# Buffer addresses, more places for split weights, fewer raw ones, and a new order of the gate and own-tile steps

### What is the reference?

```python
x = x + _mlstm_mixer(_rmsnorm(x, g0), ...)      # layer 0, both directions
x = x + _swiglu(_rmsnorm(x, f0), w_gu0, w_down0)
h = _rmsnorm(x, g1)                             # layer 1: GLA
q, k, v, r, a_f, a_b = split(h @ w_in)
lg = log_sigmoid(a @ w_a2 + b_a) / 16           # per direction
os_ = _rmsnorm(gla_scan(q, k, v, lg_f) + flip(gla_scan(flip(...), lg_b)), head_g)
x = x + (merge_heads(os_) * silu(r)) @ w_out
h = _rmsnorm(x, f1); g, u = split(h @ w_gu)     # d_ff = 2816
x = x + (silu(g) * u) @ w_down
return _rmsnorm(x, norm_final_g)
```

### What was edited?

Small tiles are moved to the front with a filler `edge`, so that the large ones begin at multiples of 2048 bytes; the rows of `v_hi` and `v_lo` grow from 258 to 272 floats, of which 258 are used. The split places become four from `AT_V1[0]` on and six from `S_OUT1` on; the raw ones from `S_DEEP` on become eight instead of ten. `rows_g` shares its memory with `ke`. Steps of TensorE, ScalarE and VectorE in the GLA stage and at the start of the second channel mixer change their order. The slots' reads in the mixer are one slot further ahead.

```diff
-NSIX, NDEEP = 6, 10
+NSIX, NDEEP = 6, 8
-W_AT = places(((0, (0, 1)), (S_Q1, (2, 1, 0)), (AT_V1[0], (3, 1, 0))))
+W_AT = places(((0, (0, 1)), (S_Q1, (2, 1, 0)), (AT_V1[0], (3, 1, 0, 5)), (S_OUT1, (4, 3, 1, 2, 0, 5))))
+EDGE = 72
+V_ROW = DV + 16
...
+        edge = sb("edge", [P, EDGE])      # after all small tiles, ahead of raw, w_hi, w_lo
...
-            v_hi, v_lo = [sb(n, [P, NH, TT, DV + 2], F32R, r) for n in ("v_hi", "v_lo")]
+            v_hi, v_lo = [sb(n, [P, NH, TT, V_ROW], F32R, r) for n in ("v_hi", "v_lo")]
...
-            raw_8_9 = [sb(f"raw{i}", [P, SLOT], F32, r) for i in (8, 9)]
+            w_hi_4, w_lo_4 = sb("w_hi4", [P, SLOT], F32R, r), sb("w_lo4", [P, SLOT], F32R, r)
...
+        rows_g = ke[:, 2:NH, :, :].rearrange("p h d n -> p (h d n)")
@@ TensorE
             by_feature(S_K1[1], [4, 5], h_of[2],
-                       between={2: [do(own_scores, 0), do(own_scores, 1)], 5: [do(all_scores, 0), do(all_scores, 1)]})
+                       between={3: [do(own_scores, 0)], 4: [do(own_scores, 1)], 6: [do(all_scores, 0)],
+                                7: [do(all_scores, 1)]})
...
             heads_output(1, 0)
+            turn_own(0, 0, y_tok)
             heads_output(1, 1)
-            turn_own(0, 0, y_tok)
...
-                by_token(S_OUT1 + i, half, [(4 + cb, own)], (own_hi, own_lo))
+                by_token(S_OUT1 + i, half, [(4 + cb, own)], (own_hi, own_lo),
+                         inside={1: do(turn_own, 1, 0, x_own)} if i == 3 else {})
...
-            turn_own(1, 0, x_own)
-            turn_own(1, 1, x_own)
...
-                        by_token(FFN1_AT["gu", p, half], half, [(1 + p % 2, own)], (own_hi, own_lo))
+                        by_token(FFN1_AT["gu", p, half], half, [(1 + p % 2, own)], (own_hi, own_lo),
+                                 inside={0: do(turn_own, 1, 1, x_own)} if p == half == 0 else {})
@@ ScalarE
             split(S_K1[1])
-            exponentials(0)
             act.wait_ge(slot_done, S_Q1 + 2)
             act.wait_ge(own_col_ready, 2)
             S.mul(sq[:, 0, :], bank[6][:, :], own_col[:, 1:2]).then_inc(q_taken, 1)
-            exponentials(1)
+            exponentials(0)
...
+                if c == 0:
+                    split(AT_R1[1])
                 if c == 2:
                     take_r(0)
+                    log_exp_table()
                 if c == 4:
-                    split(AT_R1[1])
+                    split(AT_R1[1] + 1)
+            split(S_OUT1)
+            split(S_OUT1 + 1)
+            own_heads(1)
+            split(S_OUT1 + 2)
+            own_high(0, 0)
+            split(S_OUT1 + 3)
+            silu_table()
+            take_r(1)
+            split(S_FFN1)
+            own_high(0, 1)
@@ VectorE
-            split(S_Q1 + 1)
             log_gates(0)
             log_gates(1)
+            split(S_Q1 + 1)
+            take_k(0)
             own_gates(0)
+            split(S_K1[1])
             sums(0)
             sums(1)
-            split(S_K1[1])
-            take_k(0)
...
             sums(2)
-            sums(3)
...
             scores_low(0)
             scores_low(1)
+            sums(3)
             take_k(1)
...
+            split(S_OUT1 + 2)
+            split(S_OUT1 + 3)
+            own_y(1)
+            own_gain(0, 1, C_HEAD[1])
+            own_low(0, 1)
+            split(S_FFN1)
+            residual(0, S_OUT1 + 3)
+            split_half(S_FFN1 + 1, 0)
+            own_gain(1, 0, C_GAIN[3])
+            residual(1, S_OUT1 + 4)
+            own_low(1, 0)
+            own_gain(1, 1, C_GAIN[3])
+            split_half(S_FFN1 + 1, 1)
+            own_low(1, 1)
```

More of the change, by code:

```diff
@@ L130, in sb @@
             return to.enter_context(nc.sbuf_tensor(name, shape, dt))
+        consts = sb("consts", [P, NCONST])
+        ident, ones = sb("ident", [P, P]), sb("ones", [P, P])
+        eps_col = sb("eps_col", [P, 1])
+        den = sb("den", [P, 2, 2])
+        picks, piv = sb("picks", [P, 2, P]), sb("piv", [P, NH, 2, 2])
+        rstd_col, own_col = sb("rstd_col", [P, 2, TT]), sb("own_col", [P, 2])
+        head_sq, head_rstd = sb("head_sq", [P, 2, TT]), sb("head_rstd", [P, 2, TT])
+        own_sq, own_rstd = sb("own_sq", [P, 3, 4]), sb("own_rstd", [P, 3, 4])
+        edge = sb("edge", [P, EDGE])
         raw = [sb(f"raw{i}", [P, SLOT]) for i in range(NRAW)]
@@ L135, in build @@
         w_lo = [sb(f"w_lo{i}", [P, SLOT], F32R) for i in range(2)]
-        consts = sb("consts", [P, NCONST])
-        ident, ones = sb("ident", [P, P]), sb("ones", [P, P])
-        eps_col = sb("eps_col", [P, 1])
         sq, sq_sum, rstd = sb("sq", [P, 2, T]), sb("sq_sum", [P, T]), sb("rstd", [P, T])
@@ L142, in build @@
         ht = sb("ht", [P, 2, T])
[L143 to L146, removed]
         with ExitStack() as r:
@@ L164, in build @@
             silu_0, prod_0 = sb("silu_0", [P, 2, T], F32, r), sb("prod_0", [P, 2, T], F32, r)
+        with ExitStack() as r:
+            w_hi_5 = sb("w_hi5", [P, SLOT], F32R, r)
         k_all, ke = sb("k_all", [P, NH, T]), sb("ke", [P, NH, 2, P])
@@ L201, in build @@
             rows_m = sb("rows_m", [100, T], F32R, r)
+            sel = sb("sel", [100, 36], F32R, r)
         with ExitStack() as r:
             a_lo = sb("a_lo", [P, FB, T], F32R, r)
+        with ExitStack() as r:
+            w_lo_5, g_final = sb("w_lo5", [P, SLOT], F32R, r), sb("g_final", [P, D], F32, r)
         lg, own_lg = sb("lg", [P, NH, 256 + T]), sb("own_lg", [P, 2, 2, P])
@@ L206, in build @@
             w_hi.append(sb("w_hi2", [P, SLOT], F32R, r))
-        with ExitStack() as r:
-            g_final = sb("g_final", [P, D], F32, r)
         g_hi = sb("g_hi", [P, KC, 2 * P], F32R)
         with ExitStack() as r:
-            raw_8_9 = [sb(f"raw{i}", [P, SLOT], F32, r) for i in (8, 9)]
+            w_hi_4, w_lo_4 = sb("w_hi4", [P, SLOT], F32R, r), sb("w_lo4", [P, SLOT], F32R, r)
         x_hi = sb("x_hi", [P, KC, TT, P], F32R)
[L213 to L216, removed]
+        raw += [sb(f"raw{i}", [P, SLOT]) for i in range(NRAW, NSIX)] + raw_6_7
+        rows_g = ke[:, 2:NH, :, :].rearrange("p h d n -> p (h d n)")
         with ExitStack() as r:
@@ L219, in build @@
         g_lo = sb("g_lo", [P, KC, 2 * P], F32R)
[L220 to L223, removed]
+        w_hi += [w_hi_3, w_hi_4, w_hi_5]
+        w_lo += [w_lo_3, w_lo_4, w_lo_5]
         a_sb = sq_sum[:, :].rearrange("p (h d n) -> p h d n", h=2, d=2)
@@ L378, in by_feature, with by_token @@
                 last.then_inc(slot_done, 1)
-            def by_token(n, half, outs, parts, between=(), tile_done=None):
+            def by_token(n, half, outs, parts, between=(), tile_done=None, inside={}):
                 pe.wait_ge(w_lo_ready, n + 1)
@@ L389, in by_token @@
                                      (hi[:, k, :], lo[:, k, :]), kk == 0, kk == KC - 1)
+                        if k in inside:
+                            inside[k]()
                     if i == len(outs) - 1:
@@ L482, in output @@
                                  (p_hi[:, d, at_c:at_c + P], p_lo[h % 2][:, d, at_c:at_c + P]),
-                                 (v_hi[:, h, j, :], v_lo[:, h, j, :]), j == js[0], j == js[-1])
+                                 (v_hi[:, h, j, 0:DV + 2], v_lo[:, h, j, 0:DV + 2]), j == js[0], j == js[-1])
                 last.then_inc(pv_ready, 1)
@@ L672, in turn_own @@
                     pe.wait_ge(own_tok, half + 1)
+                    pe.wait_ge(g_lo_ready, 2 * KC)
                 else:
@@ L764, in split @@
                 act.wait_ge(raw_loaded[i], 16 * use)
-                if before is not None:
-                    act.wait_ge(slot_done, before + 1)
-                elif n == S_Q1:
+                if n == S_Q1:
                     act.wait_ge(slot_done, S_DN[1] + DN)
@@ L771, in split @@
                     act.wait_ge(own_parts, 2)
+                elif n == AT_R1[0] + 1:
+                    act.wait_ge(at_mm, NH)
+                elif n == S_OUT1:
+                    act.wait_ge(g_mm, 2 * KC)
+                elif n == S_OUT1 + 3:
+                    act.wait_ge(slot_done, AT_V1[1] + 2)
+                elif before is not None:
+                    act.wait_ge(slot_done, before + 1)
                 w = slot_width(n)
@@ L776, in log_exp_table, with silu_table @@
                 S.preload_act_table_set("natural_log_exp_and_others")
+            def silu_table():
+                S.preload_act_table_set("silu_and_others")
             def square(e, c):
@@ L1073, in own_high @@
                 act.wait_ge(own_gained, 2 * n + half + 1)
-                act.wait_ge(slot_done, S_OUT1 + 4 if n else AT_R1[1] + half + 1)
+                act.wait_ge(slot_done, S_OUT1 + 2 * half + 2 if n else AT_R1[1] + half + 1)
                 S.copy(own_hi[:, 4 * half:4 * half + 4, :], gained[:, 4 * half:4 * half + 4, :]).then_inc(own_hi_ready, 1)
@@ L1088, in _ @@
             S.copy(q_own[:, :, :], bank[2][:, :].rearrange("p (h n) -> p h n", h=NH)).then_inc(qt_taken, 1)
```

(63 more changed lines are left out.)

### What does the profiler show before the change?

The page is one execution under the profiler, slowest core; times in us unless marked ns, Lnnn a source line. Parts: engine busy times, 40 slices in busy tenths (PEclk is TensorE's granted clock), DMA queues, the critical chain, the costliest instruction groups (busy, mean ns, idle before and its releaser), DMA issues.

```text
span 840.6 us, 9616 instructions; the slowest of 8 cores (835.8 to 840.6 us)
## 1 busy us (share of the span) xinstructions
PE 816.1 (97%) x3848; PEld 668.3 (79%) x3848; DVE 474.8 (56%) x628; ACT 383.1 (46%) x508; POOL 116.3 (14%) x131
## 2 busy tenths in 40 slices
PE   8899999999899999999999999999999999999996
PEld 6688878888687888888888888888787799778885
DVE  3774358887554333233442333335669885888885
ACT  4532258776334222222122222233346666877775
POOL 2201043444121111110000011111110010000001
PEclk9999999999999999999999999999999999999999
DMA  8423220103842322222222222202234126999990
GB/s 214 173 103 104 96 81 21 51 1 88 281 171 85 101 83 95 101 76 100 101 101 100 101 101 100 73 28 104 97 126 151 51 100 210 309 346 341 342 329 25
DMA packets 17900, 110.48 MB, mean 131 GB/s; under 512 B 2112, under 2 KB 2624, under 8 KB 5696
## 3 DMA queue, kind: packets, MB, share of 16 engines
q1 hardware_dynamic: 17856, 109.87, 38.4%
HBM read 109.34 MB, written 0.52 MB: 131 GB/s over the span
## 4 chain that ended last, share of the span: by engine, by line
PE 87%; DVE 6%; ACT 3%; DMA 2%; issue 1%; SPq 1%; ACTq 0%; DVEq 0%
PE bank L351 85%; DMA xT<-in_x 2%; DVE w_lo L1193 1%; ACT w_hi L773 1%; SPq L318 1%; DVE w_lo L1233 1%; PE bank L535 0%; DVE sum_b L1523 0%; PE bank L495 0%; PE bank L734 0%; DVE ht L1206 0%; DVE lg L1493 0%; DVE own_lg L1402 0%; ACT sq L1052 0%; ACT w_hi L824 0%
## 5 line engine op out<-in xcount | busy, mean ns | idle before, releaser
L1193 DVE TENSOR_TENSOR w_lo<-raw,w_hi 128x2048 fp32r<-128x2048 f32 (+1 forms) x98 | 221.1, 2259 | 147.2 <-ACT w_hi L773 146.3
L773 ACT CAST w_hi<-raw 128x2048 fp32r<-128x2048 f32 (+1 forms) x99 | 185.2, 1873 | 97.7 <-PE bank L351 97.6
L351 PE MATMUL bank<-hB_hi,w_hi 128*128 128x512 f32 x392 | 155.9, 398 | 0.8 <-DVE k_all L1479 0.8
L351 PE MATMUL bank<-hB_lo,w_hi 128*128 128x512 f32 x392 | 154.8, 395 | 0.0
L351 PE MATMUL bank<-hB_hi,w_lo 128*128 128x512 f32 x384 | 151.7, 395 | 0.0
L973 ACT ACTIVATE silu<-silu 128x512 f32<-128x512 f32 x22 | 13.9, 634 | 172.7 <-DVE silu L1444 172.7
L351 PEld LDWEIGHTS bank<-hB_hi,w_hi 128*128 128x128 f32 x392 | 73.6, 188 | 18.7 <-DVE k_all L1479 1.0
L351 PEld LDWEIGHTS bank<-hB_lo,w_hi 128*128 128x128 f32 x392 | 73.7, 188 | 17.8 <-issue 0.2
L351 PE MATMUL bank<-hA_hi,w_hi 128*128 128x512 f32 x200 | 80.0, 400 | 6.9 <-DVE w_lo L1233 2.4
L351 PEld LDWEIGHTS bank<-hB_hi,w_lo 128*128 128x128 f32 x384 | 72.1, 188 | 17.4
L1444 DVE TENSOR_TENSOR silu<-bank,rstd 128x512 f32<-128x512 f32 x22 | 15.2, 692 | 113.1 <-PE bank L351 108.6
(11 more groups left out here) (229 smaller groups left out, 1306.6 us busy)
## 6 DMA issues: line engine op xcount, KB each, us to landing
raw<-in_w SPq DMA_DIRECT2D x95, 1024.0 KB, 5.9
xT<-in_x SPq DMA_DIRECT2D x7, 512.0 KB, 7.7
raw<-in_w SPq DMA_DIRECT2D x6, 256.0 KB, 12.3
raw<-in_w_gate SPq DMA_DIRECT2D x2, 512.0 KB, 7.4
raw<-in_w SPq DMA_DIRECT2D x2, 512.0 KB, 3.7
raw<-in_w SPq DMA_DIRECT2D x4, 128.0 KB, 5.7
xT<-in_x SPq DMA_DIRECT2D x2, 256.0 KB, 4.8
w_a<-in_a SPq DMA_DIRECT2D x1, 512.0 KB, 3.1
```

What stands on the lines that cost most here:

```text
L351: return nc.tensor.matmul(out, lhsT, rhs, start=start, stop=stop)
L773: S.copy(w_hi[at][:, 0:w], raw[i][:, 0:w]).then_inc(w_hi_ready, 1)
L1193: V.tensor_tensor(w_lo[at][:, 0:w], raw[i][:, 0:w], w_hi[at][:, 0:w].bitcast(F32), ALU.subtract).then_inc(w_lo_ready, 1)
```

### How long did it take before?

| | us |
|---|---|
| median of 3 runs | 840.64 (840.5 to 841.23) |
| profiled execution, its own time | 842.66 |
| its span (core 4, the slowest) | 840.6 |
| spans of the 8 cores | 835.8 to 840.6 |
| TensorE matmuls busy | 816.1 (97%) |
| VectorE busy | 474.8 (56%) |
| ScalarE busy | 383.1 (46%) |
| GpSimd busy | 116.3 (14%) |

### What happened to the run time?

New time over old: 0.9834, so faster.

| | before | after |
|---|---|---|
| median, us | 840.93 (4 runs) | 826.28 (4 runs, 825.88 to 829.38) |
| ratio | | 0.9834, interval 0.981 to 0.9859 |
| span of the profiled execution, us | 840.6 | 824.4 |
| TensorE matmuls busy, us | 816.1 | 799.7 |

The account below looks back on a forecast made before the run. TensorE was taken to bound the kernel, busy 816.1 of 840.6 us; savings of 2.2 us and 1.8 us in GLA stage waits, together 4.0 us, gave 836.6 us, range 834.4 to 839.6.

Parts of the forecast that it names:

- 4.0 us of TensorE's waits in the GLA stage: Between 640 and 745 us, the new order was to save 2.2 and 1.8 us of TensorE's waits, together 4.0 us.
- The direction: Whole kernel: faster, at a chance of 0.77, against 0.12 for within 0.2% and 0.11 for slower.
- the moved addresses: Large tiles' new start addresses, anywhere in the kernel: expected to change nothing, with no size given.
- the waits ahead of the query matmuls: GLA stage: 1.8 us waiting for `z_taken`, to go once `log_gates` stands ahead of the 2.28 us split on VectorE.
- for `k_all`: GLA stage: TensorE's 0.8 us wait, to be taken away by `take_k(0)` ahead of the next split.
- for `at_lo`: GLA stage: TensorE's 1.0 us wait, VectorE's chain to it shortened by moving `sums(3)` behind, about 2 us as an estimate.
- the 3.0 us for `own_lo`: GLA stage, two waits: earlier turns and preloaded silu table hide the first, the second shrinks little; 1.8 us saved.
- 1.4 us of the first three to come back: GLA stage: of 3.6 us only 2.2 counted, the rest returning as a wait for own scores or later `g_lo`.
- eight raw places are enough: Weight stream: two fewer cost nothing if it stays ahead; otherwise the channel mixer's end waits for weights, 843.0 us.

### Why was the prediction wrong?

The prediction was 836.6 us, from 4.0 us of TensorE's waits in the GLA stage that a new order of steps would save; the kernel took 826.28 us against 840.93. The direction was right, the size and the reason were not: the 4.0 us did not come, and that the kernel got faster at all is in the main owed to a term that the prediction had put at nothing. The right direction was mostly luck.

**The step that failed: "From the moved addresses I expect nothing."** No reason was given for that, and the addresses are the main cause. Before, the split weights in places 0 and 1, which hold all weights of layer 0, started 128 bytes off a multiple of 256 from the tiles they are multiplied with, and 512-column matmuls followed each other 232.4 ns apart; after, the distances are multiples of 256 and the pace is 226.9 ns. Layer 0 has some 2,430 such matmuls on a TensorE that is nearly always busy; times 5.5 ns they are 13.4 us, and layer 0 ends 13.4 us earlier (620.8 to 607.4). Over the whole kernel TensorE's busy time is 16.4 us shorter (816.1 to 799.7). The kernel before with nothing changed but the places of small tiles, so that large ones are at multiples of 256 bytes, took 827.25 us against 841.46. The new kernel with its split places 0 and 1 moved back by 128 bytes took 839.99 us. The new kernel with every large tile 128 bytes higher stayed at 826.74 us, so it is the distance that counts. VectorE and ScalarE gained nothing from the addresses: a split took 2,259 ns before and 2,256 after, a copy 1,873 and 1,874.

The Trainium skill, TensorE: Matmul & The Clock Gate, section Step-by-step: what each phase is for, says that TensorE has two independent read ports and that loading the next tile's weights takes no read bandwidth from the running matmul. Read as a rule of pace, it would have the distance between the two tiles cost nothing. The measurement does not fit that: with sizes and order of the layer 0 matmuls the same, 128 bytes of distance cost 5.5 ns for each. Whether it is the two reads that meet, no run shows.

The hint was in the trace before the change: down slots of the second mixer, which lay in another place, ran at 227 ns a matmul (9 in 2.04 us), the gate and up slots beside them at 232 ns (9 in 2.09 us). I had read the busy share of 97% as a floor and looked for gain in idle time alone.

**The second step that failed: 4.0 us of waits saved.** The prediction counted 2.2 us of the waits ahead of the query matmuls (1.8 us, put down to `z_taken`), for `k_all` (0.8 us) and for `at_lo` (1.0 us), and 1.8 us of the 3.0 us for `own_lo`. It allowed 1.4 us of the first three to come back. The first two waits did go, and `own_lo` fell from 3.0 to 1.8 us. But more came back than was allowed: 1.7 us for `lg` (the second pair of `log_gates`, whose softplus now comes later on ScalarE), 1.9 us for `g_lo`, 1.7 us for `y_tok` ahead of the earlier turn (0.2 before), and 1.4 us for `at_lo` in place of 1.0. The chain of waits after shows where one of the `g_lo` waits comes from:

```profile
687.31 0.47 ACT g_hi L1055
687.80 1.28 ACT L1059
689.10 0.69 ACT r_own L1059
689.80 1.28 ACT L789
691.47 0.47 ACT g_hi L1055
691.94 1.80 ACT w_hi L786
693.76 0.41 DVE w_lo L1215
```

Two table loads of 1.28 us now stand among the gathered products, one of them the log table that used to come behind them. The listed waits of the stage were 7.1 us on the core profiled before and are 8.5 us after. On four cores before, the stage lasted 126.3 to 126.4 us, after 126.6 to 126.7 on all. At equal addresses, with the old order and the large tiles at multiples of 256 bytes, it lasted 126.1 us on three cores: for cores like these the reordering costs 0.5 us.

**What the reordering does give, and was not foreseen.** On the other four cores before, the stage took 128.1 to 128.2 us. There TensorE's granted clock falls to half, 1.2 GHz, for 3.4 us, twice: at 643 to 645 us, after TensorE stood idle for 1.8 us ahead of the query matmuls, and at 735 to 738 us, after it waited 0.35 us for the residual and 1.4 us for `own_lo`. The cores that did not fall had these waits too, and 0.8 us for `k_all` besides. The two stretches on one of these cores, before:

```profile
640.00:650.00 10.00, 8.17 (x29) 6.21 (x29) 9.79 (x23) 4.08 (x8) 0.00 (x0) 0.83 0.58 210
735.00:745.00 10.00, 8.62 (x33) 6.73 (x32) 8.30 (x8) 7.24 (x10) 0.00 (x0) 0.83 1.00 344
```

and the same places of the stage in the kernel with the old order and the good addresses, again on one of its cores that fell:

```profile
625.00:635.00 10.00, 7.95 (x28) 6.08 (x28) 9.79 (x23) 4.02 (x8) 0.00 (x0) 0.83 0.58 210
720.00:730.00 10.00, 8.62 (x33) 6.75 (x31) 8.28 (x8) 7.23 (x11) 0.00 (x0) 0.83 1.00 342
```

The clock of 0.83 is a mean over each 10 us. With the new order, in the kernel after and in four variants of it, none of 40 profiled cores fell in this stage; with the old order 9 of 16 did, one of them only once. Why is not shown: the new order has waits of 1.7 and 1.4 us within 8 us of each other in the same stage, and no fall came. Falls of the same length also came at about 210 us, where nothing was reordered, on 10 of all 56 cores. Two falls cost 1.7 to 1.8 us (128.1 against 126.4 us before, 127.8 against 126.1 at the good addresses), so on cores that would fall the reordering gives 1.1 to 1.2 us net at equal addresses. What it gives the kernel is small: 841.46 against 839.99 us at the old distance, of which 0.7 us (82.8 to 82.1 in the second mixer) go with the larger ring, which puts fewer slots into places 0 and 1; and 827.25 against 826.28 us at the good addresses, where the two kernels' executions overlap (826.36 to 828.02, 825.88 to 829.38), which is not clear of noise.

**The transfers.** That eight raw places are enough, as predicted, held: the second mixer took 81.5 us, what its matmuls take at the new pace (81.4 us in the kernel with ten raw places and the good addresses), with no wait for weights listed.

### What carries over to other kernels?

A busy TensorE is not a TensorE at its peak: compare the spacing of equal matmuls across stages and places before looking for gain in the waits, since 2% of pace on a full engine outweighed every wait here. For matmuls like these, keep the starts of moving and stationary tiles a multiple of 256 bytes apart, and small odd-sized tiles in one block at the front or the end. When steps are reordered, list all waits of the stage after, as those that go are easily replaced, and look at every core's clock, as the slowest core sets the time.

### What did the runs show of the hardware?

- The pace of float32r matmuls with 512 columns depends on the distance between the starts of their moving and stationary tiles: 226.9 ns at multiples of 256 bytes (distances of 0 and of 768 bytes within 2048 were run), 232.4 ns at 128 bytes off (the weights 384 bytes past the other tile within 2048 in the kernel before, 128 bytes short of it in the new kernel with these places moved back). With the weights 64 bytes short it was 228.5 to 230.1 ns where they are the stationary operand and 233.3 to 233.4 ns where they are the moving one. Rows that straddle a multiple of 2048 bytes cost nothing (226.9 ns with them too). Other distances, types and sizes were not run; the 256-column matmuls of the GLA stage are 118 to 120 ns apart before and after.
- With `w_hi` (high part of the weights) alone 128 bytes off and `w_lo` (low part) in step, also the matmuls with `w_lo` as stationary operand slow down, to 234.9 ns, more than with both off, while those with `w_lo` as moving operand take 226.0 ns; the kernel took 840.78 us. What inside TensorE or its reads makes this is open.
- Waits of 1.7 to 2.1 us in an otherwise full TensorE (the second of them in two pieces) were followed by a half clock for 3.4 us on some cores and not on others of the same run with the same waits. Two such falls made cores with equal work differ by 1.7 us in one stage.
